# Squares added in pairs on VectorE before six norms' sums on TensorE, and rotary angles moved into the convolution's loop

## The edit

For six norms (`PAIRED`) VectorE adds the squares of tiles 2p and 2p+1 in place, and TensorE sums the four results instead of eight tiles. The rotary angles go from the start into the convolution's loop, in three parts behind tiles 1, 2 and 3 (the loop on VectorE is unrolled for it; TensorE's and ScalarE's stay loops); the first two pieces of the modulation go from the convolution's output stage to behind tiles 4 and 5. ScalarE takes the sines in the output stage instead of ahead of the convolution. The squares of the norm `final` are taken two units of the mLSTM earlier, and one block's high half behind a small root.

```diff
+PAIRED = ("conv", "ffn1", "mla", "ffn2", "final", "peer")
...
         @block.tensor
+            def norm_pair(name, p):
+                if p == 0:
+                    wait(pe, rooted, NORM_NO[name])
+                pe.wait_ge(squares_paired, pairs_before(name) + p + 1)
+                mm = pe.matmul(norm_bank(name), const("ones"), sq[:, 2 * p + 1], start=p == 0, stop=p == DC // 2 - 1)
+                if p == DC // 2 - 1:
+                    mm.then_inc(summed, 1)
             def norm_sums(name, first=0):
-                for c in range(first, squares_of(name)):
-                    norm_sum(name, c)
+                if name in PAIRED:
+                    for p in range(first // 2, DC // 2):
+                        norm_pair(name, p)
+                else:
+                    for c in range(first, squares_of(name)):
+                        norm_sum(name, c)
...
-                    if c >= 2:
-                        norm_sum(norm, c - 2)
+                    if c in (4, 6):
+                        norm_pair(norm, c // 2 - 2)
...
                     features(block_no(first), b0, xh, xl, normed_before(norm))
-                    norm_sums(norm, DC - 2)
+                    norm_sums(norm, DC - 4)
                     features(block_no(first + 1), (b0 + 1) % RING, xh, xl)
...
         @block.scalar
-            sc_e.wait_ge(angles, 1)
-            nc.scalar.activation(ang[:, 7], ang[:, 3], ACT.Sin).then_inc(trig, 1)
-            nc.scalar.activation(ang[:, 6], ang[:, 4], ACT.Sin, bias=cols[:, 1:2], scale=-1.0).then_inc(trig, 1)
...
                     if c >= 1:
                         ahead(block_no(FIRST[stage] + c))
+                    if c == 2:
+                        sc_e.wait_ge(angles, 1)
+                        nc.scalar.activation(ang[:, 7], ang[:, 3], ACT.Sin).then_inc(trig, 1)
+                        nc.scalar.activation(ang[:, 6], ang[:, 4], ACT.Sin, bias=cols[:, 1:2], scale=-1.0).then_inc(trig, 1)
...
-                if unit >= 4:
-                    square("final", 2 * unit - 8, h)
-                    square("final", 2 * unit - 7, h)
-            ahead(block_no(FIRST["proj"] + 29))
+                if 2 <= unit < 6:
+                    square("final", 2 * unit - 4, h)
+                    square("final", 2 * unit - 3, h)
             sc_e.wait_ge(m_sq, TB * BH)
             nc.scalar.activation(ms[:, 5], ms[:, 4], ACT.Sqrt, bias=cols[:, 0:1], scale=1.0 / BD).then_inc(m_root, 1)
+            ahead(block_no(FIRST["proj"] + 29))
             late_root("final")
...
         @block.vector
+            def pair_squares(name, p):
+                dve.wait_ge(squares, squares_before(name) + 2 * p + 2)
+                v.tensor_tensor(sq[:, 2 * p + 1], sq[:, 2 * p], sq[:, 2 * p + 1], ALU.add).then_inc(squares_paired, 1)
...
-            rotary_angles()
+            for p in range(DC // 2):
+                pair_squares("conv", p)
             ahead(block_no(0))
             ahead(block_no(1))
...
-            conv_tile(0, block_no(0))
-            with dve.Fori(1, DC) as c:
-                conv_tile(c, block_no(0, c))
...
+            for c in range(DC):
+                conv_tile(c, block_no(3 * c))
+                if c == 1:
+                    rotary_turns()
+                elif c == 2:
+                    rotary_reduced()
+                elif c == 3:
+                    rotary_angles()
+                elif c == 4:
+                    dve.wait_ge(csilu_ready, 1)
+                    ada_piece(0)
+                elif c == 5:
+                    ada_piece(1)
...
                     if late and c >= 1:
                         late_rest(late, c - 1)
+                    if late and c in (3, 5, 7):
+                        pair_squares(late, (c - 3) // 2)
                 if late:
                     late_rest(late, DC - 1)
-            dve.wait_ge(csilu_ready, 1)
-            add_out("conv_out", beside=early_pieces, late="ffn1")
+                    pair_squares(late, DC // 2 - 1)
+            add_out("conv_out", late="ffn1")
...
             lat0 = block_no(FIRST["latent"])
             ahead(lat0)
+            for p in range(DC // 2):
+                pair_squares("mla", p)
             ahead(after(lat0, 1))
...
             late_rest("ffn2", DC - 1)
+            for p in range(DC // 2):
+                pair_squares("ffn2", p)
...
                 v.tensor_scalar(hb[:, b, i], acc[:, 3, 0:P], ms[:, 6, unit:unit + 1], None, ALU.mult).then_inc(m_out, 1)
+                if 3 <= unit < 7:
+                    pair_squares("final", unit - 3)
...
             peer_rest(DC - 1)
+            for p in range(DC // 2):
+                pair_squares("peer", p)
```

More of the change, by code:

```diff
@@ L322, in build @@
         squares = sem("squares")
+        squares_paired = sem("squares_paired")
         summed = sem("summed")
@@ L447, in squares_before, with pairs_before @@
             return sum(squares_of(m) for m, _, _ in NORMS[:NORM_NO[name]])
+        def pairs_before(name):
+            return DC // 2 * PAIRED.index(name)
         def scaled_before(name):
@@ L1731, in _, with rotary_turns @@
                                     ).then_inc(lo_ready, 1)
-            def rotary_angles():
+            def rotary_turns():
                 dve.wait_ge(pos_in, 16)
@@ L1739, in rotary_angles, with rotary_reduced @@
                 chain(v.tensor_scalar(ang[:, 2], ang[:, 2], -ROUND, None, ALU.add))
+            def rotary_reduced():
                 for k, part in enumerate(TWO_PI_PARTS):
@@ L1742, in rotary_angles @@
                                                  op0=ALU.mult, op1=ALU.add))
+            def rotary_angles():
                 chain(v.tensor_scalar(ang[:, 3], ang[:, 1], PI_BELOW, -PI_BELOW, ALU.min, ALU.max))
@@ L1761, in conv_tile @@
                 base = c * (CW + 1)
-                first = blk[1] is None
+                first = c == 0
                 used(blk)
@@ L1827, in add_out @@
                         late_rest(late, c - 1)
+                    if late and c in (3, 5, 7):
+                        pair_squares(late, (c - 3) // 2)
                 if late:
                     late_rest(late, DC - 1)
-            def early_pieces(c):
-                if c in (3, 6):
-                    ada_piece(c // 3 - 1)
-            dve.wait_ge(csilu_ready, 1)
-            add_out("conv_out", beside=early_pieces, late="ffn1")
+                    pair_squares(late, DC // 2 - 1)
+            add_out("conv_out", late="ffn1")
             def ffn(stage, norm_name, turn, pieces_of, late=None, beside=None):
```

## The computation

```python
def rms_norm(x, g):
    xf = x.astype(jnp.float32)
    y = xf * lax.rsqrt(jnp.mean(xf * xf, axis=-1, keepdims=True) + RMS_EPS)
    return (y * g.astype(jnp.float32)).astype(x.dtype)

def rope_tables(positions):
    inv_freq = ROPE_THETA ** (-jnp.arange(0, QK_ROPE_DIM, 2, dtype=jnp.float32) / QK_ROPE_DIM)
    ang = positions.astype(jnp.float32)[..., None] * inv_freq
    return jnp.cos(ang), jnp.sin(ang)
...
            h = h + short_conv_mixer(rms_norm(h, ...), ...)
            h = h + swiglu_ffn(rms_norm(h, ...), ...)
...
    mod = jax.nn.silu(c) @ w_ada[l] + b_ada[l]
```

## Where the time went without the edit

| what | value |
|---|---|
| time, median of 3 runs | 1640.76 us (1638.33 to 1642.14) |
| profiled execution: time / span | 1644.25 us / 1642.6 us |
| TensorE matmul busy (PE) | 1623.8 us, 99% of the span |
| VectorE busy (DVE) | 1319.9 us, 80% |
| ScalarE busy (ACT) | 867.7 us, 53% |
| granted TensorE clock, mean | 0.994 |
| chain that ended last, by engine | PE 82%, DVE 14%, ACT 2%, issue 1%, DMA 1% |
| memory traffic | 338.05 MB, mean 206 GB/s |

### Profiler output for the unedited kernel

How to read it: one execution, slowest core, us unless ns; L and a number is a source line. 1 busy time by engine, 2 the same in 40 slices (tenths; PEclk the granted TensorE clock), 3 DMA queues, 4 the chain that set the end, 5 groups by cost and what they waited for, 6 DMA issues and landing times.

```text
span 1642.6 us, 38414 instructions
## 1 busy us (share of the span) xinstructions
PE 1623.8 (99%) x13588; PEld 1590.7 (97%) x13588; DVE 1319.9 (80%) x2177; ACT 867.7 (53%) x1389; POOL 98.2 (6%) x187
## 2 busy tenths in 40 slices
PE   9999999999999999999999999999999999999998
PEld 8999999988999998989999999999999999999998
DVE  7778777886777787686768999989998788888886
ACT  5454445655444466575565455555555554444554
POOL 0000000000010000000000000000000112211110
PEclk9999999999999999999999999999999999999998
DMA  7557787444687744434546777765555778777774
GB/s 239 191 193 247 261 254 255 156 151 134 230 281 259 251 164 158 143 129 152 172 162 202 227 241 227 224 204 164 172 161 174 226 238 244 241 242 239 242 242 136
DMA packets 108267, 338.05 MB, mean 206 GB/s; under 512 B 13456, under 2 KB 29840, under 8 KB 108080
## 3 DMA queue, kind: packets, MB, share of 16 engines
q1 hardware_dynamic: 76032, 275.81, 52.7%
q0 software_dynamic: 13600, 44.19, 9.1%
q10 hardware_dynamic: 18576, 17.28, 3.0%
HBM read 319.79 MB, written 17.43 MB: 205 GB/s over the span
## 4 chain that ended last, share of the span: by engine, by line
PE 82%; DVE 14%; ACT 2%; issue 1%; DMA 1%; DVEq 0%; ACTq 0%; SPq 0%
PE wk L522 14%; PE wk L524 14%; PE wk L523 14%; PE acc L522 11%; PE acc L523 11%; PE acc L524 10%; DVE wl L1661 5%; PE acc L1069 3%; PE wk L584 2%; PE wk L755 1%; ACT wh L1137 1%; DVE idx L2349 1%; DVE idx L2343 1%; DVE s L2345 1%; DVE val L2341 0%
## 5 line engine op out<-in xcount | busy, mean ns | idle before, releaser
L1137 ACT ACTIVATE wh<-raw 128x1024 fp32r<-128x1024 f32 x520 | 550.9, 1060 | 523.3 <-PE acc L524 239.1
L1661 DVE TENSOR_TENSOR wl<-raw,wh 128x1024 fp32r<-128x1024 f32 x520 | 635.8, 1224 | 160.7 <-ACT wh L1137 156.0
L522 PE MATMUL wk<-xh,wh 128*128 128x256 f32 x2232 | 633.1, 284 | 5.8 <-DVE wl L1727 1.5
L523 PE MATMUL wk<-xl,wh 128*128 128x256 f32 x2232 | 621.4, 278 | 0.0
L524 PE MATMUL wk<-xh,wl 128*128 128x256 f32 x2232 | 621.2, 278 | 0.0
L522 PEld LDWEIGHTS wk<-xh,wh 128*128 128x128 f32 x2232 | 422.7, 189 | 10.7 <-DVE wl L1661 4.4
L523 PEld LDWEIGHTS wk<-xl,wh 128*128 128x128 f32 x2232 | 421.8, 189 | 0.3
L524 PEld LDWEIGHTS wk<-xh,wl 128*128 128x128 f32 x2232 | 421.0, 189 | 0.0
L522 PE MATMUL acc<-ph,wh 128*128 128x256 f32 x1024 | 283.1, 276 | 0.0
L523 PE MATMUL acc<-pl,wh 128*128 128x256 f32 x1024 | 282.7, 276 | 0.0
L524 PE MATMUL acc<-ph,wl 128*128 128x256 f32 x1024 | 282.7, 276 | 0.0
(11 more groups left out here) (362 smaller groups left out, 2198.8 us busy)
## 6 DMA issues: line engine op xcount, KB each, us to landing
raw<-stream SPq DMA_DIRECT2D x522, 512.0 KB, 4.3
ada_w<-ada POOLq DMA_DIRECT2D x48, 512.0 KB, 4.9
put_off<-acts ACTq DMA_DIRECT2D x125, 128.0 KB, 3.4
acts<-put_off POOLq DMA_DIRECT2D x125, 128.0 KB, 3.6
bias<-band_bias POOLq DMA_DIRECT2D x8, 192.0 KB, 4.9
h<-x_in SPq DMA_DIRECT2D x2, 512.0 KB, 6.5
sk<-sub_keys POOLq DMA_DIRECT2D x1, 1024.0 KB, 6.3
out<-sq SPq DMA_DIRECT2D x4, 256.0 KB, 2.1
```

Source lines behind the costliest of these rows:

```text
L522: pe.matmul(out_ap, a_hi, b_hi, start=start, stop=False, skip_group_check=skip)
L523: pe.matmul(out_ap, a_hi, b_lo, start=False, stop=False, skip_group_check=skip)
L1137: nc.scalar.activation(wh[:, blk[0] % RING], raw[:, blk[0] % RING], ACT.Copy).then_inc(hi_ready, 1)
L1661: v.tensor_tensor(wl[:, s], raw[:, s], wh[:, s].bitcast(F32), ALU.subtract).then_inc(lo_ready, 1)
```

## Forecast, written ahead of the run

TensorE, busy 99% of the span, was taken as the bound: 24 matmuls x 0.43 = 10.4 us, less 1.2 us lost behind VectorE, gives 9.2 us off 1640.8 us. Predicted 1631.6 us, range 1627.5 to 1636.5.

## Measured

Faster: a run takes 0.54% less time than it did.

The changed kernel takes 1631.08 us (median of 5 runs, 1628.86 to 1634.6); the kernel before took 1640.76 us beside it. The ratio is 0.9946, 95% interval 0.9935 to 0.9957: 7 to 10.7 us less, 8.9 us in the middle (the two medians lie 9.7 us apart). It is faster. The profiled execution took 1631.05 us, its span is 1629.4 us.

The account below looks back on a forecast made before the run.

Parts of the forecast that it names:

- the main term: Six norms sum four tiles instead of eight: 24 matmuls at 0.43 us leave TensorE's queue, 10.4 us.
- the term that was mis-sized: Deduction of 1.2 us from the 10.4 us, for sums' savings lost where VectorE comes to lead.
- the two stages that it named: Latent stage: 0.4 to 1 us lost once VectorE's 1.33 us wait is gone; query stage: something like it may be lost.
- The additions are free: VectorE's 24 added pairs, 0.42 us each, about 10 us in all, fall mostly where VectorE idles.
- What the prediction feared on the other side: VectorE waits for squares ahead of the weights' halves, TensorE starves: about 1651 us; held unlikely, slower given 0.03.
- the moved steps: Convolution: angles (ten small steps, three tiles) and two modulation pieces just fit VectorE's 1.3 us idle time per tile.
- The prediction's 1.7 us: At the start additions replace the angles, so VectorE reaches the first blocks no later and the root comes about 1.7 us earlier.

## Afterwards

### Why the prediction was right, and which of its terms were off

The prediction was 1631.6 us, the measurement 1631.08 us. The direction and the main term were right, but two smaller terms were off, in opposite directions, and that the total came out within 0.5 us is luck.

**The main cause: 24 sums less on a TensorE that is busy 99% of the span.** The prediction priced them at 0.43 us each from the chain, 10.4 us. With each of the sums that remain in the six norms done twice, and all else of the change kept, the kernel took 0.9986 of the time before, and the change 0.9946: the matmuls account for 0.0040 of 1640.8 us, 6.6 us, about three quarters of the 8.9 us gained. By the two intervals that is an estimate of 4 to 9 us. The clock explains little of it: the mean granted clock was 0.9954 in the five runs of the changed kernel and 0.9953 in the ten with the sums doubled, and 0.0010 of it would be worth 1.6 us (an estimate, 0.0010 of the time). The traces show it norm by norm. Each number is the difference of two starts in one trace, first without pairs (all else of the change kept) and then with them: start to first reciprocal 19.30 to 17.70 us (1.6); third output tile of the convolution to the reciprocal of the first feed-forward network 19.55 to 17.88 us (1.7); from the latent stage's first reciprocal to its second 6.27 to 4.97 us (1.3); reciprocal of the query's latent to that of the second feed-forward network 80.84 to 79.17 us (1.7); reciprocal of the expert layer's norm to the first matmul on its keys 10.75 to 9.35 us (1.4). That is 7.7 us from five norms. The second of these stretches differs by 0.6 us among the five profiles with eight sums (19.21 to 19.79 us); the others repeat to about 0.3 us or better among profiles of like kernels.

**The sixth norm gives nothing; this is the term that was mis-sized.** The prediction took 1.2 us off the 10.4 us, because VectorE would come to lead behind the sums of the latent stage, and perhaps at the query stage. The latent stage lost 0.4 us, the lower end of the 0.4 to 1 us given, as VectorE's wait of 1.33 us there was used up; the stage of the expert layer's queries lost 0.3 us. But the largest loss stood where the prediction had none: in the norm behind the mLSTM (`final`), TensorE soon has to wait for heads that VectorE scales, and of the 1.72 us saved 1.1 us became that wait. From VectorE's product for the last head to the reciprocal of this norm it took 19.94 us with four sums and 19.95 us with this norm alone summed from eight tiles again; there the wait was gone, and the kernel took 1630.97 us, no longer than with all six paired. So by the traces 10.4 us shrank by about 2.7 us, not 1.2 us. But for the two stages that it named, the prediction took sums that stand whole on the chain for time that is saved whole. These sums stood on it too (3.62 us at 694.81 us in the trace of before), but the path beside them was only a little shorter: TensorE began to turn the heads at 703.93 us, and VectorE had scaled the last of them at 702.92 us, 1.0 us earlier. The new place of one block's high half, behind the small root, made VectorE's side 0.5 us later still (4.52 us from the last head's product to the reciprocal of the mLSTM's roots, 3.99 us before).

**The additions are free, as forecast.** They take 419 ns each and VectorE is busy 8.4 us longer, but the kernel with pairs and doubled sums (1639.22 us) and the kernel with neither pairs nor doubling (1639.04 us) do the same work on TensorE and take the same time, to within the 1.6 us or so to which each is known. In the latent stage all four fit into a gap of 2.18 us and left 0.53 us of it. What the prediction feared on the other side, that VectorE waits for squares ahead of the weights' halves and TensorE starves, did not come about: the row of TensorE's waits for low halves is 2.2 us in all after the change and 2.1 us before. In the convolution, too, the moved steps found room, as the prediction had it, though the angles are nine small steps there and not ten: seven tiles took 52.56 us with the angles and the two pieces of the modulation among them (no pairs) and 52.55 us without (the loop unrolled and nothing else).

**The angles had to leave the start, for one norm's gain.** With the angles ahead of the additions again the first reciprocal started at 19.67 us for 17.70 us, which takes back the 1.6 us of that norm. The prediction's 1.7 us was right for that stretch. In the whole time it can't be seen (0.9947 for 0.9946, each known to 0.0011 to 0.0014).

**Something in the new places gives about 2 us that the prediction did not have.** Without any pair, but with the angles, the pieces of the modulation and the early squares in their new places, the kernel took 0.9985 (0.9974 to 0.9995) of the time before. Unrolling the loop alone gave 0.9999 (0.999 to 1.0008), and all new places but the early squares of the norm `final` 0.9993 (0.9984 to 1.0002). Which of them it is stays open: the intervals overlap, and no stretch of the traces holds the difference. This gain (2.5 us by the middle of the first interval, 0.8 to 4.3 us by its ends) and the loss that the prediction lacked (1.5 us) about cancel, which is why the total came out so near.

### What to carry to other kernels

When one engine is busy 99% of the span, count what leaves its queue, and then look at each place for what that engine waits on next: where TensorE's next wait was for an engine that was not sped up, the saving there was zero, although the sums stood on the chain. Work for a less busy engine is free if it is put into a gap that the trace shows and not ahead of something that the busy engine needs soon. Judge a theory by the saving at each place and not by the total alone, since two errors of about 2 us cancelled here.

### What the runs showed of the hardware

A plain float32 matmul of 128x256 takes 0.43 us of TensorE (eight in 3.45 us), while each of the three products of a weight tile takes 0.113 to 0.118 us: 3.7 times as long. The Trainium skill, "FP8 and Floating Point Precision" (TensorE Precision Notes), says that true FP32 takes 4 passes; 3.7 times is near to that.

The granted clock fell in the profile of before, in a stretch that the profile shows as fully busy, and did not in that after. Both, in stretches (us, busy time of PE, PEld, DVE, ACT, POOL with counts, granted clock, DMA share, GB/s); first before, then after:

```profile
402.00:412.00 10.00, 10.00 (x61) 9.58 (x60) 6.36 (x7) 4.84 (x7) 0.00 (x0) 0.81 0.21 67
412.00:430.00 18.00, 18.00 (x145) 17.95 (x145) 10.86 (x16) 6.23 (x8) 0.53 (x1) 0.92 0.58 196
```

```profile
396.00:406.00 10.00, 10.00 (x82) 9.79 (x81) 8.17 (x13) 5.98 (x9) 0.00 (x0) 1.00 0.35 112
406.00:424.00 18.00, 18.00 (x159) 17.95 (x158) 14.05 (x20) 7.83 (x11) 1.60 (x3) 1.00 0.70 229
```

The means of 0.81 and 0.92 are mixtures of the two levels, 2.4 and 1.2 GHz: at 411 us the matmuls of the kernel before start every 0.21 us, and ahead of the sums every 0.11 to 0.12 us. Ahead of the fall TensorE did eight float32 sums of a norm and then 32 one-column matmuls. From this norm's reciprocal to the next it took 185.72 us with the fall and 182.55 us without, 3.2 us. In the five profiles with eight sums here the clock of 400 to 420 us was 0.83, 0.83, 0.91, 0.91 and 0.91; in the three with four sums 1.00, 1.00 and 0.91. Shorter sums seem to make the fall rarer, but eight profiles don't show it. Over all runs the mean granted clock was 0.9954 to 0.9963 in the three kernels with four sums here and 0.9950 to 0.9955 in the five with eight. The Trainium skill, "TensorE: Matmul & The Clock Gate" (Part 1), puts the lower clock down to an idle TensorE; here the rows show it busy for all of the 10 us, so busy time as the profile counts it does not tell when the clock will fall.

In the convolution TensorE ran at one of two paces at a full clock (1.00): 0.1178 us from matmul to matmul in the kernel before (a tile of 72 matmuls took 8.48 us) and, for a part of the stage, in the changed kernel, and 0.1133 us (the mean distance of 229 starts from 36 to 62 us) in the changed kernel with one norm unpaired, whose program is the same up to there. Seven tiles took 54.60 us in the kernel before and 54.57 us in the changed kernel, 52.55 to 52.57 us in five of the other kernels and 53.86 us in the sixth. Both paces also stand in one trace: before, the matmuls start every 0.118 us from 687.9 to 690.5 us and every 0.114 us from 691.0 to 693.5 us. What sets the pace was not found. It makes 2 us between two executions, so a stretch of one profile can't price a change of that size in this stage.
